# Convolution, SiLU and channel sums of a DeltaNet branch placed beside the input projection that feeds them

## What was changed

The pieces of the projection are taken in another order: the six that hold the convolved channels first, then `nk`, `nv`, `nq` and `dz`. Beside them VectorE convolves two channel groups after each of the first six pieces (all twelve groups, none on GpSimd), ScalarE applies SiLU one piece later, GpSimd squares queries and keys, and TensorE adds up the squares ahead of the pieces 3 to 6 (counted from 0). The sums are copied out after piece 8, turned ahead of piece 10, and GpSimd raises them to -1/2. The convolution, the squares and the sums leave the attention's block, and the sums' turn and power leave the block after it. `CX` and the weight ring change places in the arena; the third load of the ring now waits for the first eight products of `ada`, whose weights lay where it lands. The convolved channels are written over `CX`.

```diff
@@ setup
+        ORDER = (6, 7, 8, 9, 10, 11, 2, 3, 4, 5, 0, 1, 12, 13)
-        WR = [cut(16384 + i * 4096, KD, 256) for i in range(NWR)]
+        WR = [cut(a, KD, 256) for a in (20576, 24672, 8192)]
...
-                for c in range(NWR):
-                    load_in(sp, c)
+                for p in range(NWR):
+                    if p == 2:
+                        sp.wait_ge(s_au, KD)
+                    load_in(sp, p)
@@ the projection's block
-        CX = cut(8192, 12, 2, 260)
+        CX = cut(14336, 12, 2, 260)
+        FX = cut(14336, 12, 520)[:, :, 0:NTOK]
+        conv_tmp, sq = cut(12288, 2, NTOK), cut(13312, 2, NTOK)
...
             def _(pool):
+                for c in range(8):
+                    pool.wait_ge(s_si, c + 1)
+                    if c >= 2:
+                        pool.wait_ge(s_ssp, c - 1)
+                    pool.tensor_tensor(sq[:, c % 2, :], FX[:, c, :], FX[:, c, :], ALU.mult).then_inc(s_sq, 1)
+                pool.wait_ge(s_sse, 1)
+                link(pool.tensor_tensor(RL, RL, mhalf[:, 0:32], ALU.pow))
+                queries = RL.rearrange("p (i c) -> p i c", c=8)[:, :, 0:4]
+                pool.tensor_scalar(queries, queries, float(P) ** -0.5, None, ALU.mult).then_inc(s_rl, 1)
...
             def _(pe):
+                def sums(q):
+                    for c in (2 * q, 2 * q + 1):
+                        pe.wait_ge(s_sq, c + 1)
+                        pe.matmul(bank[6][0:8, :], cst("eighth")[:, 7 - c:15 - c], sq[:, c % 2, :], start=(c == 0), stop=(c == 7)).then_inc(s_ssp, 1)
...
+                for j, (p, m) in enumerate(in_jobs):
+                    s, c = p % NWR, ORDER[p]
                     if m == 0:
-                        pe.wait_ge(s_il, c + 1)
+                        if 3 <= p < 7:
+                            sums(p - 3)
+                        elif p == 10:
+                            turn_sums()
+                        pe.wait_ge(s_il, p + 1)
...
             def _(act):
+                def conv_silu(q):
+                    act.wait_ge(s_cd, 10 * q + 10)
+                    for m in range(2):
+                        act.activation(FX[:, 2 * q + m, :], conv_tmp[:, m, :], ACT.Silu).then_inc(s_si, 1)
...
+                for p in range(WCH):
+                    evacuate(act, 0, s_pe_a, p)
+                    split(p + 2)
+                    if 1 <= p <= PAIRS:
+                        conv_silu(p - 1)
+                    if p == 8:
+                        act.wait_ge(s_ssp, 8)
+                        act.activation(sq[0:8, 0, :], bank[6][0:8, :], ACT.Copy).then_inc(s_srow, 1)
...
             def _(dve):
+                def convolve_pair(q):
+                    halves = lambda v: v.rearrange("p (s n) -> p s n", s=2)
+                    dve.wait_ge(s_pad, 2)
+                    dve.wait_ge(s_pe_a, q + 1)
+                    dve.wait_ge(s_pe_v, q + 1)
+                    if q:
+                        dve.wait_ge(s_si, 2 * q)
+                    for k in range(TAPS):
+                        for m in range(2):
+                            c, a = 2 * q + m, halves(conv_tmp[:, m, :])
+                            if k == 0:
+                                dve.tensor_scalar(a, CX[:, c, :, 0:256], DNCONV(0, c), None, ALU.mult).then_inc(s_cd, 1)
+                            else:
+                                dve.wait_ge(s_cd, 10 * q + 2 * (k - 1) + m + 1)
+                                dve.scalar_tensor_tensor(a, CX[:, c, :, k:k + 256], DNCONV(k, c), a, ALU.mult, ALU.add).then_inc(s_cd, 1)
...
+                for p in range(WCH):
+                    evacuate(dve, 1, s_pe_v, p)
+                    if p < PAIRS:
+                        convolve_pair(p)
+                    split(p + 2)
+                    if p == 9:
+                        dve.wait_ge(s_stu, 1)
+                        dve.tensor_scalar(RL, bank[7][:, 0:32], EPS, None, ALU.add).then_inc(s_sse, 1)
@@ the attention's block
-        FX = cut(14432, 12, NTOK)
-        conv_pool, conv_dve, conv_act, s_conv = convolve("dn", 12, 4, CX, FX, DNCONV, cut(27232, 2, 512))
...
-                  mask_and_convolve, gates_act, lambda act: (gates_end(act), conv_act(act)),
-                  lambda dve, j: (gates_dve(dve, j), conv_dve(dve, 40 * j // 32, 40 * (j + 1) // 32), ada_dve_beside(dve, j)), bias_ready=(s_ncol, 4),
-                  dve_after=squares, pe_after=sums, pe_beside=ada_pe_beside, sp_beside=ada_sp_beside)
+                  mask_bias, gates_act, gates_end,
+                  lambda dve, j: (gates_dve(dve, j), ada_dve_beside(dve, j)), bias_ready=(s_ncol, 4),
+                  pe_beside=ada_pe_beside, sp_beside=ada_sp_beside)
@@ the block after it: ScalarE's copy of the sums, TensorE's turn, VectorE's addition of EPS and GpSimd's power are gone
```

More of the change, by code:

```diff
@@ L277, in build, with load_in @@
         NWR, WCH = 3, 14
-        WR = [cut(16384 + i * 4096, KD, 256) for i in range(NWR)]
-        WRH = [cut(18432 + i * 4096, KD, 256) for i in range(NWR)]
+        ORDER = (6, 7, 8, 9, 10, 11, 2, 3, 4, 5, 0, 1, 12, 13)
+        WR = [cut(a, KD, 256) for a in (20576, 24672, 8192)]
+        WRH = [cut(a + 2048, KD, 256) for a in (20576, 24672, 8192)]
         wg = sb_split("gate_weights", KD * 16, [P, KD, 16])
         s_wg = sem("gate_w")
-        def load_in(sp, c):
-            sp.dma_start(WR[c % NWR], WIN[:, :, c * 256:c * 256 + 256]).then_inc(s_wi0[c % NWR], 16)
+        def load_in(sp, p):
+            c = ORDER[p]
+            sp.dma_start(WR[p % NWR], WIN[:, :, c * 256:c * 256 + 256]).then_inc(s_wi0[p % NWR], 16)
         xn0 = G[:, 0:4, :]
@@ L698, in build @@
         nqT, nkT, V, zT = cut(0, 4, NTOK), cut(2048, 4, NTOK), cut(4096, T, 512), cut(6144, 4, NTOK)
-        CX = cut(8192, 12, 2, 260)
+        CX = cut(14336, 12, 2, 260)
+        FX = cut(14336, 12, 520)[:, :, 0:NTOK]
+        conv_tmp, sq = cut(12288, 2, NTOK), cut(13312, 2, NTOK)
+        RL = small[:, 64:96]
         natb = cut(23136, 2, 8, 256)
@@ L706, in build @@
             ("in_product", "in_copied_act", "in_copied_dve", "nat_bias_in", "in_w_high", "in_w_low"))
-        in_jobs = [(c, m) for c in range(WCH) for m in range(4 if c in (4, 5) else 2)]
-        made = [sum(cc <= c for cc, _ in in_jobs) for c in range(WCH)]
+        s_pad = sem("conv_pads")
+        in_jobs = [(p, m) for p in range(WCH) for m in range(4 if ORDER[p] in (4, 5) else 2)]
+        made = [sum(pp <= p for pp, _ in in_jobs) for p in range(WCH)]
+        PAIRS = 6
+        s_cd, s_si, s_sq, s_ssp, s_srow, s_stu, s_sse, s_rl = (sem(f"dn_{x}") for x in
+            ("convolved", "conv_silu", "squares", "norm_sums", "norm_rows", "norm_rows_turned", "norm_sums_eps", "rnorm"))
         with nc.Block() as block:
@@ L714, in _ @@
                 ada_load_bias(sp, 1)
-                for c in range(NWR, WCH):
-                    sp.wait_ge(s_pj, made[c - NWR])
-                    load_in(sp, c)
+                for p in range(NWR, WCH):
+                    sp.wait_ge(s_pj, made[p - NWR])
+                    load_in(sp, p)
                 for m in range(3):
@@ L722, in _, with turn_sums @@
             def _(pool):
-                pool.memset(CX[:, :, :, 0:2], 0.0)
-                pool.memset(CX[:, :, :, 258:260], 0.0)
+                link = linker(pool, "pool")
+                pool.memset(CX[:, :, :, 0:2], 0.0).then_inc(s_pad, 1)
+                pool.memset(CX[:, :, :, 258:260], 0.0).then_inc(s_pad, 1)
+                for c in range(8):
[7 more added lines that the diff above has]
+                pool.tensor_scalar(queries, queries, float(P) ** -0.5, None, ALU.mult).then_inc(s_rl, 1)
             @block.tensor
             def _(pe):
-                for j, (c, m) in enumerate(in_jobs):
-                    s = c % NWR
-                    if m == 0:
-                        pe.wait_ge(s_il, c + 1)
+                def sums(q):
+                    for c in (2 * q, 2 * q + 1):
+                        pe.wait_ge(s_sq, c + 1)
+                        pe.matmul(bank[6][0:8, :], cst("eighth")[:, 7 - c:15 - c], sq[:, c % 2, :], start=(c == 0), stop=(c == 7)).then_inc(s_ssp, 1)
+                def turn_sums():
+                    pe.wait_ge(s_srow, 1)
+                    for i in range(T):
+                        mm = pe.transpose(bank[7][:, 8 * i:8 * i + 8], sq[0:8, 0, i * P:i * P + P], ident[0:8, 0:8])
+                    mm.then_inc(s_stu, 1)
+                for j, (p, m) in enumerate(in_jobs):
+                    s, c = p % NWR, ORDER[p]
+                    if m == 0:
+                        if 3 <= p < 7:
[3 more added lines that the diff above has]
+                        pe.wait_ge(s_il, p + 1)
                     if j >= 6:
@@ L742, in _ @@
                 pe.wait_ge(s_il, WCH + 1)
+                pe.wait_ge(s_sse, 1)
                 for g in range(2):
@@ L747, in _, with evacuate @@
                 mm.then_inc(s_pj, 1)
-            def evacuate(eng, parity, s_done, c):
```

(42 more changed lines are left out.)

## The program it belongs to

```python
nq, nk, nv, dq, dk, dv, dz, dg = split_cols(h @ w_in, EV_SIZES)      # and the same for the context tokens

def delta_inputs(q, k, v, gates, conv_w, a_log, dt_bias):
    qkv = jax.nn.silu(conv_centred(jnp.concatenate([q, k, v], axis=-1), conv_w))   # 5 taps, each channel alone
    q, k, v = jnp.split(qkv, [512, 1024], axis=-1)
    q = l2norm(to_heads(q, DN_HEADS)) * DN_DK ** -0.5                # 4 heads of 128 channels
    k = l2norm(to_heads(k, DN_HEADS))
    ...

def l2norm(x):
    return x * lax.rsqrt(jnp.sum(x * x, axis=-1, keepdims=True) + EPS)
```

## The kernel as it stood

| | before |
|---|---|
| median of 3 runs | 2502.55 us (2502.16 to 2502.84) |
| the profiled execution: its own time, its span | 2501.17 us, 2499.1 us |
| TensorE matmul busy | 2232.7 us (89%) |
| VectorE busy | 1480.5 us (59%) |
| ScalarE busy | 1114.8 us (45%) |
| GpSimd busy | 241.5 us (10%) |

### One profiled run, no edit

One profiled execution on the slowest core, in us unless ns is written; L12 is line 12 of the kernel. 1 busy time (PEld: TensorE's weight loads), 2 busy tenths in 40 slices (PEclk: granted clock), 3 DMA queues, 4 the chain that ended last, 5 costly groups with the idle time before them and its releaser, 6 DMA issues. The chain is left out here.

```text
span 2499.1 us, 28247 instructions
## 1 busy us (share of the span) xinstructions
PE 2232.7 (89%) x11222; PEld 1791.9 (72%) x11222; DVE 1480.5 (59%) x1463; ACT 1114.8 (45%) x1198; POOL 241.5 (10%) x203
## 2 busy tenths in 40 slices
PE   4998897999769998977996679999999999999995
PEld 2884346898658887867655558888878887888884
DVE  2223644535742222244294478888888887888884
ACT  3121222221232222223143357777777777777772
POOL 0003800424100000000162000000000000000000
PEclk8999898999889999998978779999999999999998
DMA  6333851000123331223001079999999999999993
GB/s 240 101 135 152 312 195 66 1 1 1 68 84 101 94 92 51 101 66 108 13 0 40 29 264 362 361 347 361 347 347 346 361 347 337 347 360 348 360 357 118
DMA packets 236666, 482.55 MB, mean 193 GB/s; under 512 B 11374, under 2 KB 80167, under 8 KB 230135
## 3 DMA queue, kind: packets, MB, share of 16 engines
q1 hardware_dynamic: 236391, 478.59, 54.1%
q0 software_dynamic: 144, 2.10, 0.2%
HBM read 479.57 MB, written 1.08 MB: 192 GB/s over the span
## 5 line engine op out<-in xcount | busy, mean ns | idle before, releaser
L134 DVE TENSOR_TENSOR arena_r<-arena,arena_r 128x2048 fp32r<-128x2048 f32 (+2 forms) x450 | 922.5, 2060 | 316.4 <-ACT arena_r L130 314.4
L130 ACT ACTIVATE arena_r<-arena 128x2048 fp32r<-128x2048 f32 (+2 forms) x450 | 773.7, 1731 | 326.8 <-DMA arena<-in_moe_w 270.2
L2102 PE MATMUL bank<-arena_r,gate_rows_r 128*128 128x512 f32 x896 | 350.5, 391 | 0.0
L139 PE MATMUL bank<-hT_r,arena_r 128*128 128x512 f32 (+2 forms) x656 | 255.4, 389 | 37.3 <-DVE arena_r L134 37.3
L2100 PE MATMUL bank<-arena_r,arena_r 128*128 128x512 f32 x672 | 267.0, 397 | 0.0
L2101 PE MATMUL bank<-arena_r,arena_r 128*128 128x512 f32 x672 | 261.5, 389 | 0.0
L140 PE MATMUL bank<-catT_r,arena_r 128*128 128x512 f32 (+2 forms) x656 | 254.7, 388 | 0.0
L141 PE MATMUL bank<-hT_r,arena_r 128*128 128x512 f32 (+2 forms) x656 | 254.2, 388 | 0.0
L2136 PE MATMUL bank<-arena_r,hT_r 128*128 128x512 f32 x448 | 185.5, 414 | 10.8 <-DVE catT_r L2280 10.8
L2102 PEld LDWEIGHTS bank<-arena_r,gate_rows_r 128*128 128x128 f32 x896 | 168.8, 188 | 36.3
L2137 PE MATMUL bank<-arena_r,hT_r 128*128 128x512 f32 x448 | 175.5, 392 | 0.0
(11 more groups left out here) (362 smaller groups left out, 3222.4 us busy)
## 6 DMA issues: line engine op xcount, KB each, us to landing
arena<-in_moe_w SPq DMA_DIRECT2D x336, 1024.0 KB, 5.3
gate_rows<-in_ada_w SPq DMA_DIRECT2D x40, 1024.0 KB, 7.0
arena<-in_ffn_w SPq DMA_DIRECT2D x44, 512.0 KB, 5.1
arena<-in_ev_w_in SPq DMA_DIRECT2D x14, 1024.0 KB, 5.4
arena<-in_ffn_w SPq DMA_DIRECT2D x11, 1024.0 KB, 4.9
arena<-in_od_w_in SPq DMA_DIRECT2D x9, 1024.0 KB, 5.2
arena<-in_ada_w SPq DMA_DIRECT2D x8, 1024.0 KB, 17.9
arena<-in_ev_w_out SPq DMA_DIRECT2D x4, 1024.0 KB, 8.0
```

Of the source, the lines that this page charges most:

```text
L130: return act.activation(rounded(hi), v, ACT.Copy)
L134: return dve.tensor_tensor(rounded(v), v, rounded(hi).bitcast(F32), ALU.subtract)
L139: pe.matmul(acc, xh_, wh_, start=start, stop=False)
L2102: mm = pe.matmul(out_bank, lo, wh[:, k, :], start=False, stop=(kk == KD - 1))
```

## Timing with the edit

The kernel now needs 0.59% less time.

| | before | after |
|---|---|---|
| median | 2502.55 us (2498.86 to 2506.14, 7 runs) | 2486.57 us (2481.24 to 2493.53, 7 runs) |
| ratio | | 0.9941, 95% interval 0.9926 to 0.9956 |
| the profiled execution, its span | 2501.17 us, 2499.1 us | 2481.24 us, 2479.3 us |
| VectorE, GpSimd busy | 1480.5, 241.5 us | 1481.6, 188.3 us |

The account below looks back on a forecast made before the run. The prediction took TensorE to bound the projection, with attention and a serial tail following. Its terms, -19 + 6.9 + 0.4 + 1 - 1 = -11.7 us, gave 2491 us, range 2484 to 2498.

Parts of the forecast that it names:

- The tail: Between attention and spreading matmuls: 20.1 us in which nothing else runs, leaving a block boundary of about 1 us, so -19 us.
- The sums' cost in the projection: On TensorE in the layer 0 input projection: sixteen passes of the channel sums at 0.43 us each add 6.9 us.
- the turn: On TensorE in the projection: turning the channel sums there adds 0.4 us.
- VectorE's work: Beside the projection: copying, low half and ten convolution taps take VectorE 10.2 us a piece against TensorE's 10.9 us.
- stalls: In the projection: 1 us allowed, since VectorE's taps can stretch beside GpSimd.
- The way to a slower kernel: In the projection: GpSimd's squares stretch VectorE's taps, costing ten taps or 20 us, ending near 2510 us; chance of slower 0.04.
- The attention: Layer 0 attention without the convolution beside it: gains little, 1 us, with DMA share 0.84 and TensorE busy 41.4 of 46 us.

## Afterwards

### Why the prediction came out close, and which of its terms did not

**The main cause.** The gain of 16.0 us is the serial tail behind the attention, 19.8 us taken off the path and 2.5 us in the work behind it, against 10.75 us more in the projection. Between the attention's last activation and the matmuls that spread the norms, the kernel did SiLUs, squares, channel sums, a turn and a power one after the other, 20.1 us (18.9 in a second profile); now 0.3 us stand there. With the convolution and SiLU moved, the pieces reordered and the ring in its new places, but the squares and sums left behind the attention, the kernel took 2498.0 us, 0.9989 of before; with the sums moved too, 0.9941. With 16.8 us of bare waiting put back in the changed kernel at that place, 0.92% came back, 19.4 us of them before the norm was done. So that place was on the path in full.

**The tail, foreseen as 19 us.** It measured 19.8 us, as no separate block boundary of a microsecond was left: the first spreading matmul starts 0.3 us after the sigmoid's end.

**The sums' cost in the projection, foreseen as 6.9 us and 0.4 us for the turn.** This step was short by 1.3 us. The passes cost what was said: with each sum multiplied twice, sixteen more passes took 6.9 us. But the sums come in four pairs, and each pair breaks the projection's stream for about 0.3 us beside its passes: with the sums behind the attention the same four pieces took 8.05 us less. The turn cost 0.55 us (the piece behind it 11.69 against 11.14 us).

**A longer stream, not in the sum.** The prediction took a piece as 10.9 us after the change too. With the ring in its new places it takes that only where the weights lie in the third buffer, and 11.15 us in the other two (without sums, and outside the two pieces of `nv`), its matmuls 0.232 and not 0.227 us apart at a granted clock of 1.00. In the kernel with the sums behind the attention this is 2.1 us, 142.7 to 144.9 us from VectorE's first copy to its last. It goes with the buffer; why a place costs this, no run shows. With 8.05 us for the sums and 0.55 us for the turn it makes up the 10.75 us by which the pieces grew (142.7 to 153.5 us).

The other 1.6 us by which the projection ended later stand ahead of that first copy. It came at 64.8 to 66.6 us in the six profiles of the changed kernel and its relatives and at 64.9 us in both of the kernel before, so how much of them belongs to the change is not settled.

**VectorE's work, foreseen as 10.2 us a piece against TensorE's 10.9, with 1 us for stalls.** A round took 9.3 us alone, as two first taps took 0.88 us (foreseen about 1.2) and eight accumulating ones 5.38 us (foreseen 6.0), and 10.85 us beside GpSimd's squares. That round would just have filled a plain piece, but it falls where TensorE's own sums have made the piece 13.2 us long, and VectorE waited 2.3 us for the product. TensorE did not wait for it. The way to a slower kernel, taps stretched for 20 us, did not come: two first taps went from 0.88 to 1.67 us, eight accumulating ones from 5.38 to 6.16 us. The Trainium skill, GPSIMD Engine Reference, Specifications, has GpSimd's SBUF interfaces shared with VectorE, with contention where VectorE reads two SBUF inputs or runs in a 2-port mode; the trace agrees, as these 1.6 us appear in the three rounds with squares beside them and in none of the other three, and in no round of the kernel with its squares behind the attention.

**The spreading, not in the sum.** This was missed and is worth 2.5 us. The prediction counted only the idle tail, not what the idle did to the work behind it: the same 64 matmuls and multiplications took 10.6 us at a granted clock of 0.75 before and 8.1 us at 1.00 after. With 17 us of idle TensorE put back they took 10.9 us at 0.73, so it is the idle time ahead that does it. The Trainium skill, TensorE: Matmul & The Clock Gate, section "What's actually happening", says that "the default state is throttled, and activity releases the throttle"; the trace agrees, with matmuls of up to 581 ns after the gap and 275 ns once the clock is full.

**The attention, foreseen to gain 1 us.** It took 4.2 us less in the profile pair. How much of that is relief from the convolution is not settled. The kernel before took 155.4 and 161.3 us for it in two profiles; four kernels without a convolution beside it took 149.4, 151.0, 151.2 and 158.2 us; the changed kernel with the whole convolution repeated beside it 158.5 us, with VectorE's share alone 153.4 us. At like clocks the gap is 4 to 6 us (0.89: 155.4 against 151.2 and 149.4) or between 0 and 3 us (0.85 to 0.86: 158.5 and 161.3 against 158.2). What moves the clock there is not shown, and it moves the time by as much as the convolution might. By whole times, repeating the convolution gave 2489.8 us and a ratio to before of 0.9956 against 0.9941, not told apart.

**The sum.** Foreseen -11.7 us, 2491 us; measured 2486.6 us. That it came so near is in part luck: 3.4 us too little for the projection (10.75 against 7.3) stand against 1 us of stalls that did not come, 0.8 us more from the tail and 2.5 us from the spreading. Corrected by what was seen: -19.8 for the tail (-18.6 with the second profile's), -2.5 for the spreading, +10.75 for the projection, 0 to -4 for the attention (the pair's difference at most), so -10.4 to -15.6 us, beside the medians' -16.0 with an interval from -11.0 to -18.5. The terms that the runs show give -10.4 to -11.6 us of it; the rest, up to 4 us in the attention, is open. The 5.5 us by which the rest of the span was shorter in the profile pair cannot be put down to the change: that stretch took 2087.3 to 2092.8 us in eight profiles of the same code.

### What to carry to other kernels

A serial chain between two busy stages can be worth more than its length, as TensorE comes back from it at a lower granted clock: here 17 us of waiting cost 19.4 us. When its work is moved into a stream of matmuls, count a price for each break of the stream and not for the passes alone, and check the round of the engine that feeds the stream with its neighbour's contention in it. A change that also moves buffers can change the stream itself, so compare a stretch of it that has no new work (here 10.88 against 11.15 us). Where a stage is fed by loads and its clock moves, two profiles of the same kernel can differ there by more than a change does; profile the kernel before twice, or compare kernels over a stretch whose code is the same, before a few microseconds are put down to a cause.

### What the runs showed of the hardware that was not expected

- The attention, the same instructions in the same kernel, took 155.4 us in one execution and 161.3 us in another, with granted clocks of 0.89 and 0.86; the projection ahead of it repeated to 0.1 us.
- A pair of float32 sums of 8 by 512 inside a dense stream of rounded matmuls costs 2.0 us, of which 1.7 us are its four passes.
- The same 48 rounded matmuls of 128 by 512 take 10.9 us with their weights in one of the ring's buffers and 11.15 us with them in the other two, in all six profiles with the ring's new places; in the old places all three buffers gave 10.88 us.
- Two VectorE multiplications by a column went from 0.88 to 1.67 us, and eight multiply-adds from 5.38 to 6.16 us, with 2.4 us of GpSimd multiplications beside them.
- A GpSimd power of 128 by 32 elements takes 5.5 us, more than the multiplication of 128 by 512 elements (1.2 us at the median).
